# Gate and up as seven half-size products: a SwiGLU feed-forward recast with Strassen's scheme on one Trainium2 core

## The chip, the core and the metric

One core of a Trainium2 chip. It has a matrix engine (TensorE, PE in the profile; PEld is its loading of weights), a vector engine (VectorE, DVE), a scalar engine (ScalarE, ACT), a general engine (GpSimd, POOL), a queue that here only issues transfers (SyncE, SP), and 16 DMA engines. Each engine runs its own program in order and waits on semaphores that the others raise. On-chip memory is SBUF (128 partitions); products are summed in PSUM banks of 512 fp32 columns. The metric is device microseconds of one launch, the median of the runs.

## The reference, cut to what matters

One decoder layer in fp32 for 1024 prompt rows and 32 sample rows, with model width D = 1024 and a hidden width of 2816:

```python
x = x + rmsnorm(mix, p['g_mix_post'])            # mixers: state-space and windowed attention
c = cross_attend(rmsnorm(x, p['g_x_pre']), mem_k, mem_v, p['w_xq'], p['w_xo'])
x = x + rmsnorm(c, p['g_x_post'])
hf = rmsnorm(x, p['g_ffn_pre'])
f = (jax.nn.silu(hf @ p['w_gate']) * (hf @ p['w_up'])) @ p['w_down']
x = x + rmsnorm(f, p['g_ffn_post'])
```

Prompt and samples share every weight of the feed-forward. `w_gate` and `w_up` are 1024 x 2816, `w_down` is 2816 x 1024.

## The kernel before, in words

**Split products.** A large product is made from three TensorE matmuls a k-tile of 128. Each operand is split in two parts: ScalarE copies it in a rounded format (hi) and VectorE subtracts that copy from the original (lo). TensorE then sums hi·hi, hi·lo and lo·hi in PSUM. Small products, among them those of the 32 samples in cross-attention, are plain fp32.

**Feed-forward (`build_ffn`).** The 1056 rows go in three groups of 384, 384 and 288 columns (nine tiles of 128 rows, the last with the 32 samples). For a group the normed rows, transposed, lie in `x_hi` and `x_lo`. Its 60 units (`UNITS`): 44 of gate and up (22 gate, 22 up, alternating), each of 8 k-tiles x 3 = 24 matmuls against 128 weight columns, then 16 units of down, two per output tile, each of 11 k-tiles x 3 = 33 matmuls. So each weight is loaded, and split, three times.

For each unit SP loads 128 columns of weight into one of four slots `raw` (L2623 and L2627, behind `lo_done` of the unit four before). ScalarE makes the hi (`hi`, L2668), VectorE the lo (`lo`, L2740), each into one of two slots and two units ahead. In gate and up ScalarE takes the gate's silu from bank 0 (L2690), VectorE multiplies it by up's bank 1 (L2758), and the product is split into `a_hi` (ScalarE, L2694) and `a_lo` (VectorE, L2762), which stay in SBUF for down. Down sums in banks 2 and 3, and ScalarE copies each output tile to `ot` (L2702).

**Norms around it.** After a group's down its rows are turned back (`post` on TensorE, L2848), eight transposes of 128 a tile; ScalarE squares and sums (L2729), GpSimd makes the root (`stat`, L2643 to L2648), VectorE scales (L2790) and adds to x (L2793), and SP stores (L2610). The norm ahead of the next group is made the same way during down (`pre`, L2713 to L2784, transposes at L2838). The posts of group g - 1 stand among the first gate units of group g. Those of the last group stand alone at the end. All x rows stay in SBUF.

**What stands ahead of it (`build_cross`).** Cross-attention ends with a stage `o2`, the last 8 panels of its output projection (`panel`, 24 matmuls of 288 columns each, L2403), each also split by ScalarE (L2170) and VectorE (L2274) and evicted by ScalarE (L2178). A hand-written order sets norm tasks at numbered places between panels, for the three tiles of the feed-forward's first group: `prea` (square, norm), `preb` (turn, copy as hi, subtract as lo), `post`, and `ahead`, the hi and lo of the first two weights:

```python
stage("o2", {(0, 0): [("prea", "f", 0)], (0, 2): [("post", "o", 3)], (1, 3): [("preb", "f", 0)],
             (2, 0): [("prea", "f", 1)], (2, 2): [("post", "o", 4)], (3, 3): [("preb", "f", 1)],
             (4, 0): [("prea", "f", 2)], (4, 2): [("post", "o", 5)], (5, 3): [("preb", "f", 2)],
             (7, 1): [("ahead", 0)], (7, 3): [("ahead", 1)]})
```

Of the kernel before, what the change touches and what calls it, by code (L numbers as in the profile page):

```python
# [1766 lines left out]
PARTS = {"w": 4, "x": 3, "o": 3, "f": 3}  # L1767
# [15 lines left out]
def walk(do):  # L1783
# [102 lines left out]
    for j in range(8):  # L1886
# [5 lines left out]
                 (7, 1): [("ahead", 0)], (7, 3): [("ahead", 1)]})  # L1892


def build_cross(nc, keep, io, xm, x_first, ot_last, next_hi, next_lo, shared, ffn_raw, ffn_hi, ffn_lo, ident, spent, panels):

    ctx = ExitStack()
    with ctx:
# [10 lines left out]
        ot = [ot_last, xm[:, 0, :].rearrange("p (k n) -> p k n", n=384), sb("ots", [P, KT, 288])]  # L1909
        in_raw, in_hi, in_lo = ffn_raw[:].rearrange("p s k n -> p (s k n)"), shared[0], shared[1]  # L1910
# [9 lines left out]
        zero = in_lo[:, 2 * D:2 * D + P]  # L1920
        pTs = (in_lo[:, 2 * D + P:2 * D + 5 * P].rearrange("p (k n) -> p k n", k=4), sb("pt", [P, 4, P])[:])
        hn = sb("hn", [P, D])
        gain = sb("gain", [P, 2, D])
        tmp = sb("tmp", [P, D])
        mhalf = sb("mhalf", [P, 2])
        mstat = sb("stat", [P, 4, 2])
        mstat2 = sb("stat2", [P, 4, 1])
        mx = sb("mx", [P, 2, 4])
        nb = sb("nb", [P, 2, 4])
        rsum = sb("rsum", [P, 2, 4])  # L1930
        ri = sb("ri", [P, 2, 4])
        smx, snb, srs, sri = (sb(n, [P, 1]) for n in ("smx", "snb", "srs", "sri"))
# [46 lines left out]
        def turn_free(u):  # L1979

            if u < 0:
                return S["memout_done"], CREDIT
            kind, t = before[u]
            if kind == "k":
                return S["memout_done"], ready(t)
            if kind == "s":
                return (S["oplo_done"], ready(part_of("o2", 2))) if t else (S["spt_done"], ready(0))
            if kind.startswith("post"):
                return S["used"], ready(norms["post", kind[4], t])
            return S["oplo_done"], ready(part_of(f"{kind}{t // 3}", t % 3))  # L1990
# [17 lines left out]
        ffn_full = raw_full + [mem_full]  # L2008
        ffn_base = [raw_count(n) for n in sorted(range(NPANELS - NRAW, NPANELS), key=lambda n: n % NRAW)] + [32]
# [8 lines left out]
        def _(sp):  # L2018
# [43 lines left out]
            sp.wait_ge(S["pT_done"], ready(7))  # L2062
            for u in range(4):
                name = "w_up" if u % 2 else "w_gate"
                sp.wait_ge(S["lo_done"], ready(NPANELS - NRAW + min(u, 2)))
                sp.dma_start(ffn_raw[:, u, 0:KT], io[name][:, P * (u // 2):P * (u // 2) + P].rearrange("(k p) n -> p k n", p=P))\
                    .then_inc(ffn_full[u], 16)
# [96 lines left out]
        def _(act):  # L2164
# [91 lines left out]
            def ffn_hi_first(u):  # L2256
                if u == 0:
                    act.wait_ge(S["turn_done"], ready(turn["s", 1]))
                    act.wait_ge(S["sc_done"], ready(15))
                    act.wait_ge(S["ptm_done"], ready(2))  # L2260
                act.wait_ge(ffn_full[u], ffn_base[u] + 16)
                act.activation(ffn_hi[:, u, 0:KT], ffn_raw[:, u, 0:KT], ACT.Copy).then_inc(S["hi_done"], 1)
# [6 lines left out]
        def _(dve):  # L2269
# [39 lines left out]
            def preb(s, t):  # L2309
                name, c = f"{s}{t // 3}", t % 3  # L2310
                sl, cols = slot_of(name), slice(P * c, P * c + P)
                dve.wait_ge(S["ophi_done"], ready(part_of(name, c)))
                dve.tensor_tensor(op_lo[sl][:, :, cols], pair[2][:].rearrange("p (k n) -> p k n", k=KT),
                                  op_hi[sl][:, :, cols].bitcast(F32), ALU.subtract).then_inc(S["oplo_done"], 1)
# [208 lines left out]
        return dict(raw_full=list(zip(ffn_full, ffn_base)), hi_done=S["hi_done"], lo_done=S["lo_done"])  # L2523


def build_ffn(nc, keep, io, xm, x_first, ot, x_hi, x_lo, raw, w_hi, w_lo, begun, ident):

    ctx = ExitStack()
    HK = FT // 2
    GUP = 2 * FT
    DOWN = 2 * KT
    UNITS = GUP + DOWN
    with ctx:
        def sb(name, shape, dt=F32):
            return ctx.enter_context(nc.sbuf_tensor("f_" + name, shape, dt))
# [378 lines left out]
```

## Time and profile before

| | |
|---|---|
| median of 3 runs | 1712.2 us (1711.99 to 1714.44) |
| profiled execution, span | 1711.1 us, mean granted clock 0.986 |
| busy: PE / PEld / DVE / ACT / POOL | 1634.2 / 1552.2 / 908.0 / 749.9 / 240.6 us |
| moved by DMA | 226.29 MB, 132 GB/s over the span |

Times of the profile are microseconds from the start of the span (us), or ns where marked. A row of the timeline is: start, duration, engine, line of the kernel, operation, out<-in by the program's names, shape, count. Matmuls overlap in the engine's pipeline, so the spacing of their starts, not the duration in the row, is what each costs a stream. The granted clock is 1.00 at 2.4 GHz and 0.50 at 1.2 GHz.

### The profile page before, as it was taken

The page shows a single profiled execution, that of the slowest core. Times are in us where ns is not written, and L with a number is a line of the kernel's source. Part 1 is how long each engine was busy: PE and PEld are TensorE (multiplying, and loading weights), DVE is VectorE, ACT ScalarE, POOL GpSimd, SP SyncE. Part 2 cuts the span into 40 slices and gives each one's busy share as a digit, 9 for nine tenths or more (in the row PEclk, how much of TensorE's full clock was granted, in tenths as well). Part 3 has the DMA queues.
Part 4 walks back from the last instruction along what each step waited for, and adds up shares of the span by engine and source line. Part 5 has one row for each costly group of instructions (what it writes and reads, how often), then busy time and mean ns, then how long its engine had stood idle before and what let it go on. Part 6 is the DMA issues. An engine that isn't in the chain of part 4 may idle for free. (4 is left out here: it accounts for less than half of the span.)

```text
span 1711.1 us, 27754 instructions
## 1 busy us (share of the span) xinstructions
PE 1634.2 (96%) x10741; PEld 1552.2 (91%) x10741; DVE 908.0 (53%) x1161; ACT 749.9 (44%) x1355; POOL 240.6 (14%) x319
## 2 busy tenths in 40 slices
PE   7999999998989989999999999999999999999996
PEld 7988888887769989999788999999999999999996
DVE  3578879986545755334454444433544443455533
ACT  4556656765334544333353333332333333344432
POOL 2013325433101111222310000000000000000000
PEclk9999999999989999999999999999999999999998
DMA  6533333334539444443536444543354443365651
GB/s 187 134 111 79 75 111 87 87 120 140 162 84 281 119 136 124 148 136 111 184 113 172 123 123 124 153 125 98 105 168 125 132 136 115 110 188 169 181 168 48
DMA packets 383827, 226.29 MB, mean 132 GB/s; under 512 B 34915, under 2 KB 373967, under 8 KB 383714
## 3 DMA queue, kind: packets, MB, share of 16 engines
q1 hardware_dynamic: 379122, 208.19, 42.4%
q0 software_dynamic: 4608, 16.78, 2.8%
q8 instruction: 64, 1.05, 0.3%
q14 instruction: 33, 0.27, 0.1%
HBM read 215.88 MB, written 10.07 MB: 132 GB/s over the span
## 5 line engine op out<-in xcount | busy, mean ns | idle before, releaser
L2740 DVE TENSOR_TENSOR ffn_lo<-ffn_raw,ffn_hi 128x1024 fp32r<-128x1024 f32 (+1 forms) x178 | 237.3, 1333 | 360.1 <-ACT ffn_hi L2668 360.1
L2807 PE MATMUL f_bank<-next_hi,ffn_hi 128*128 128x384 f32 (+1 forms) x1056 | 342.9, 325 | 10.1 <-DVE ffn_lo L2740 8.4
L2807 PE MATMUL f_bank<-next_lo,ffn_hi 128*128 128x384 f32 (+1 forms) x1056 | 342.2, 324 | 0.0
L2807 PE MATMUL f_bank<-next_hi,ffn_lo 128*128 128x384 f32 (+1 forms) x1056 | 342.1, 324 | 0.0
L2668 ACT ACTIVATE ffn_hi<-ffn_raw 128x1024 fp32r<-128x1024 f32 (+1 forms) x178 | 203.3, 1143 | 232.6 <-PE f_bank L2807 232.6
L2807 PEld LDWEIGHTS f_bank<-next_hi,ffn_hi 128*128 128x128 f32 x1056 | 199.7, 189 | 11.3 <-issue 9.2
L2807 PEld LDWEIGHTS f_bank<-next_hi,ffn_lo 128*128 128x128 f32 x1056 | 199.7, 189 | 0.0
L2807 PEld LDWEIGHTS f_bank<-next_lo,ffn_hi 128*128 128x128 f32 x1056 | 199.6, 189 | 0.0
L2807 PE MATMUL f_bank<-f_ahi,ffn_hi 128*128 128x384 f32 (+1 forms) x528 | 171.0, 324 | 0.2 <-DVE ffn_lo L2740 0.2
L2807 PE MATMUL f_bank<-f_ahi,ffn_lo 128*128 128x384 f32 (+1 forms) x528 | 170.4, 323 | 0.0
L2807 PE MATMUL f_bank<-f_alo,ffn_hi 128*128 128x384 f32 (+1 forms) x528 | 170.4, 323 | 0.0
L980 PE MATMUL bank<-next_hi,panel_hi 128*128 128x384 f32 (+1 forms) x432 | 149.9, 347 | 1.6 <-DVE panel_lo L744 1.3
L980 PE MATMUL bank<-next_hi,panel_lo 128*128 128x384 f32 (+1 forms) x432 | 139.7, 323 | 0.0
L980 PE MATMUL bank<-next_lo,panel_hi 128*128 128x384 f32 (+1 forms) x432 | 139.6, 323 | 0.0
L2274 DVE TENSOR_TENSOR panel_lo<-panel_raw,panel_hi 128x1024 fp32r<-128x1024 f32 x62 | 80.9, 1305 | 101.1 <-ACT panel_hi L2170 101.0
L744 DVE TENSOR_TENSOR panel_lo<-panel_raw,panel_hi 128x1024 fp32r<-128x1024 f32 x65 | 83.6, 1287 | 58.4 <-ACT panel_hi L558 58.2
L2690 ACT ACTIVATE f_sg<-f_bank 128x384 f32<-128x384 f32 (+1 forms) x66 | 30.6, 464 | 160.5 <-PE f_bank L2807 160.5
L2807 PEld LDWEIGHTS f_bank<-f_ahi,ffn_hi 128*128 128x128 f32 x528 | 99.2, 188 | 0.5 <-DVE ffn_lo L2740 0.5
L558 ACT ACTIVATE panel_hi<-panel_raw 128x1024 fp32r<-128x1024 f32 x66 | 69.8, 1058 | 68.0 <-PE bank L980 65.2
L2807 PEld LDWEIGHTS f_bank<-f_alo,ffn_hi 128*128 128x128 f32 x528 | 99.3, 188 | 0.0
L2807 PEld LDWEIGHTS f_bank<-f_ahi,ffn_lo 128*128 128x128 f32 x528 | 99.2, 188 | 0.0
L2403 PE MATMUL b_bank<-next_hi,panel_hi 128*128 128x384 f32 x256 | 93.4, 365 | 2.3 <-ACT xm L1468 2.3
(469 smaller groups left out, 3186.8 us busy)
## 6 DMA issues: line engine op xcount, KB each, us to landing
ffn_raw<-w_gate SPq DMA_DIRECT2D x66, 512.0 KB, 3.8
ffn_raw<-w_up SPq DMA_DIRECT2D x66, 512.0 KB, 3.9
ffn_raw<-w_down SPq DMA_DIRECT2D x48, 704.0 KB, 4.6
panel_raw<-w_in SPq DMA_DIRECT2D x108, 256.0 KB, 3.3
panel_raw<-w_xq SPq DMA_DIRECT2D x24, 512.0 KB, 3.9
panel_raw<-w_xo SPq DMA_DIRECT2D x24, 512.0 KB, 4.1
ffn_raw<-cache_mem_k POOLq DMA_DIRECT2D x16, 512.0 KB, 4.8
ffn_raw<-cache_mem_v POOLq DMA_DIRECT2D x16, 512.0 KB, 4.5
```

Source lines behind the costliest of these rows:

```text
L558: act.activation(weights(w_hi, h_hi, n), raw[:, s3], ACT.Copy).then_inc(S["hi_done"], 1)
L744: dve.tensor_tensor(weights(w_lo, h_lo, n), raw[:, s3], weights(w_hi, h_hi, n).bitcast(F32), ALU.subtract)\
L980: mm_ = pe.matmul(bank[s2][:, 0:w], a[:, s2, k, :], b[:, k, 0:w], start=(k == 0 and m == 0), stop=(k == KT - 1 and m == 2))
L2274: dve.tensor_tensor(w_lo[:, (n + 1) % 2], raw[:, (n + 1) % NRAW], w_hi[:, (n + 1) % 2].bitcast(F32), ALU.subtract).then_inc(S["lo_done"], 1)
L2403: ins = pe.matmul(bank[n % 2][:, 0:w], a[:, (n + 1) % 2, k, :], b[sl][:, k, 0:w], start=(k == 0 and m == 0), stop=(k == KT - 1 and m == 2))
L2668: act.activation(w_hi[:, s % 2, 0:kt], raw[:, s, 0:kt], ACT.Copy).then_inc(hi_done, 1)
L2690: act.activation(sg[:, s // 2, 0:w], bank[0][:, 0:w], ACT.Silu).then_inc(S["silu_done"], 1)
L2740: dve.tensor_tensor(w_lo[:, s % 2, 0:kt], raw[:, s, 0:kt], w_hi[:, s % 2, 0:kt].bitcast(F32), ALU.subtract)\
L2807: ins = pe.matmul(out, a[:, s % 2, k, :], b[:, k0 + k, 0:w], start=(first and k == 0 and m == 0), stop=(last and k == kt - 1 and m == 2))
```

## The change

The feed-forward is written anew, and the places of many buffers with it; the mixers and cross-attention's arithmetic stay.

**Gate and up.** The prompt's 1024 rows are two halves of 512 (top and bottom), the model width two halves of 4 k-tiles, and 256 columns of a weight two halves of 128. So 256 weight columns are one 2 x 2 block product, and it is made with seven block products in place of eight. A *pair* is 256 columns of `w_gate` (even) or `w_up` (odd): 22 pairs, 11 hidden blocks of 256. Each product is 4 k-tiles x 3 = 12 split matmuls of 512 columns:

- operands of rows, made once ("forms", each split in hi and lo): A11, A12 (top rows, low and high half of the width), A22 (bottom, high), S1 = A21 + A22, S2 = S1 - A11, S3 = A11 - A21, S4 = A12 - S2;
- operands of weights, made by VectorE for each pair: T1 = b12 - b11, T2 = b22 - T1, T3 = b22 - b12, T4 = T2 - b21; these and b11, b21, b22 are split in hi and lo, into a ring of four slots;
- sums from PSUM: t1 = P1 copied by ScalarE, u2 = t1 + P6, u3 = u2's bank with P7 added to it, plus t1; C11 = P1 + P2 in one bank, C22 = u3 + P5, C21 = u3 - P4, C12 = u2 + P3, where P5 and P3 (and P6 and P7) use one bank each.

ScalarE takes the gate's silu in two instructions (512 and 1536 columns), VectorE multiplies in two (`am1`, `am3`). A finished block (1 MB) is stored to DRAM (`a_rows`). P1 and P2 of pairs 0 to 3 need top rows alone and are run first; between them stand, by a table, the posts and norms of the bottom rows, their turning and the making of the forms.

**Samples.** The 32 sample rows are taken out of the groups: for each pair eight plain fp32 products of 256 columns with 32 weights, on four column groups, and two small ones that sum over those; in down eight (or six) such products of 128 columns behind every second unit of the first half.

**Down.** For each half of 512 rows, 8 output tiles of 22 k-tiles in 6 units (4, 4, 4, 4, 3, 3): 96 units, 1056 matmuls. The hidden blocks of a half come from DRAM into three slots (`held`) and are split into the places of the forms; the second half's during the first half's last tiles. Norms of the top rows stand among the second half's units, those of the bottom rows at the end. The x rows go to DRAM (`x_rows`) and come back for the last sum, into two slots (`xrow`).

**Cross-attention.** `o2` turns a fourth tile (the top half has four), and each of the four is copied twice by ScalarE: as `xT`, from which the forms are made, and as hi.

The core of the diff:

```diff
-PARTS = {"w": 4, "x": 3, "o": 3, "f": 3}
+PARTS = {"w": 4, "x": 3, "o": 3, "f": 4}
-                 (7, 1): [("ahead", 0)], (7, 3): [("ahead", 1)]})
+                 (6, 0): [("prea", "f", 3)], (7, 1): [("ahead", 0)], (7, 2): [("preb", "f", 3)], (7, 3): [("ahead", 1)]})
...
+                act.activation(F["xT"](t), pair[2][:].rearrange("p (k n) -> p k n", k=KT), ACT.Copy).then_inc(xT_done, 1)
+                act.activation(F["A_hi"][:, :, P * t:P * t + P], pair[2][:].rearrange("p (k n) -> p k n", k=KT), ACT.Copy)\
...
+            for t in range(6):
+                sp.wait_ge(S["x_done"], ready(posts["o", t]))
+                sp.dma_start(F["x_rows"][t], xt(t)).then_inc(x_stored[t // 3], 16)
...
+PRODUCTS = ("P1", "P6", "P2", "P7", "P5", "P4", "P3")
+FORM_OF = dict(P1="A11", P6="S2", P2="A12", P7="S3", P5="S1", P4="A22", P3="S4")
+FORM_ORDER = ("A22", "S1", "S3", "S2", "S4")
+EARLY = 4
+SEQUENCE = [(p, q) for p in range(EARLY) for q in ("P1", "P2")]
+SEQUENCE += [(p, q) for p in range(PAIRS) for q in PRODUCTS if p >= EARLY or q not in ("P1", "P2")]
+POSTS = (0, 1, 2, 3, 8, 4, 5, 6, 7)
+POST_AT = {6 * KT + a: q for q, a in enumerate((0, 1, 3, 5, 7))}
+HEAD = {
+    0: (("weight", 2), ("weight", 3), ("post", 6), ("post", 7), ("norm", 4)),
+    1: (("weight", 4),),
+    2: (("post", 8), ("weight", 5), ("norm", 6)),
+    3: (("turn", 4), ("weight", 6), ("norm", 5), ("form", 4)),
+    4: (("turn", 6), ("weight", 7), ("norm", 8)),
+    5: (("turn", 5), ("form", 6), ("norm", 7)),
+    6: (("form", 5), ("turn", 8)),
+    7: (("turn", 7), ("form", 7), ("weight", 8), ("weight", 9), ("weight", 10)),
+}
...
+def held_free(h, i):
+    if h == 0:
+        return AT[PAIRS - 1, ("P1", "P6", "P2", "P7", "P5", "P4")[i // 2]]
+    return NG + 6 * (KT - 1) + (0, 0, 1, 1, 2, 2, 3, 3, 4, 5, 5)[i]
... on SP
+            for i in range(3):
+                load_held(0, i)
+            load_down(0)
+            load_down(1)
+            for i in range(3, 10):
+                load_held(0, i)
+            load_down(2)
+            load_down(3)
+            store_hidden(PAIRS // 2 - 1)
+            load_held(0, 10)
... on GpSimd, in form_pool
+                pool.tensor_tensor(s_at["S2"][:], s_at["S1"][:], x[:, 0:4], ALU.subtract).then_inc(S["fp_done"], 1)
+                pool.tensor_tensor(s_at["S4"][:], x[:, 4:8], s_at["S2"][:], ALU.subtract).then_inc(S["fp_done"], 1)
... on ScalarE
+                act.activation(ring_hi[:, n % RING], src, ACT.Copy).then_inc(S["hi_done"], 1)
+                act.activation(a[:, k], held[:, x % 3], ACT.Copy).then_inc(S["ahi_done"], 1)
... on VectorE, combine (T1 to T4) and out (u2, u3, C22, C21, C12, am3)
+                    dve.tensor_tensor(tw["T1"][:], b12, b11, ALU.subtract).then_inc(S["t_done"], 1)
+                    dve.tensor_tensor(u2[:], t1_of(p)[:], bank[1][:], ALU.add).then_inc(S["out_done"], 1)
+                    dve.tensor_tensor(u3[:], t1_of(p)[:], bank[1][:], ALU.add).then_inc(S["out_done"], 1)
+            for s in range(2 * EARLY, NG + 2):
+                if s <= NG:
+                    out(s - 1)
+                ...
+                if s + 4 < NG:
+                    combine(s + 4)
+                if s < NG:
+                    lo(s + 3)
+                for i in range(PAIRS // 2):
+                    if s - 1 == (held_free(0, i) if i < PAIRS // 2 - 1 else NG):
+                        split(0, i)
... on TensorE, product and the sample products
+                elif q == "P7":
+                    after(pe, "out_done", 5 * p)
+                for k in range(4):
+                    for m, (w, f) in enumerate(((ring_hi, f_hi), (ring_hi, f_lo), (ring_lo, f_hi))):
+                        ins = pe.matmul(bank[b][:], w[:, n % RING, k, :], f[:, k, :], start=(opens and k == 0 and m == 0),
+                                        stop=(k == 3 and m == 2), skip_group_check=True)
+                for k in range(KT):
+                    c = NS * (k % 4)
+                    ins = pe.matmul(y_bank[c:c + NS, 0:256], xs[:, k, :], raw[p % 2][:, k, :], start=(k < 4), stop=(k >= 4), skip_group_check=True)
```

## Rows read from the trace of the kernel before

**Rows 1.** The page's first part: busy us of each engine, share, instructions.
```profile
PE 1634.2 (96%) x10741; PEld 1552.2 (91%) x10741; DVE 908.0 (53%) x1161; ACT 749.9 (44%) x1355; POOL 240.6 (14%) x319
```

**Rows 2.** Timeline of SP's queue at the start of the feed-forward's block.
```profile
905.23 0.34 SPq L2603 DMA_DIRECT2D xm<-g_ffn_pre  x1
```

**Rows 3.** Windows: stretch, its us, busy PE, PEld, DVE, ACT, POOL, PEclk, DMA, GB/s.
```profile
905.20:1692.50 787.30, 777.93 (x4872) 775.91 (x4872) 336.54 (x340) 283.13 (x370) 13.97 (x31) 1.00 0.46 136
1692.50:1711.10 18.60, 3.17 (x26) 2.59 (x24) 7.53 (x6) 3.75 (x7) 2.21 (x6) 0.67 0.17 64
```

**Rows 4.** Timeline of PE: matmuls of 512 (fp32), 256 and 384 columns (split).
```profile
114.94 1.88 PE L1062 MATMUL bank<-k_rr,c_slow 128*128 128x512 f32 x4
...
402.09 0.28 PE L1142 MATMUL bank<-next_lo,next_hi 128*128 128x256 f32 x1
...
402.93 0.28 PE L1142 MATMUL bank<-panel_hi,next_lo 128*128 128x256 f32 x1
...
999.96 0.34 PE L2807 MATMUL f_bank<-next_hi,ffn_hi 128*128 128x384 f32 x1
...
1009.32 0.34 PE L2807 MATMUL f_bank<-next_hi,ffn_hi 128*128 128x384 f32 x1
```

**Rows 5.** Timeline of PE: transposes and 32-row products inside streams of split matmuls.
```profile
576.51 1.04 PE L2411 MATMUL b_pair<-ident,ffn_raw 128*128 128x128 f32 x8
...
686.12 0.64 PE L2492 MATMUL b_bank<-ffn_raw 128*32 128x128 f32 x16
...
809.13 0.34 PE L2403 MATMUL b_bank<-next_hi,panel_lo 128*128 128x384 f32 x1
809.40 0.64 PE L2511 MATMUL b_bank<-ffn_raw 128*32 128x256 f32 x8
...
810.25 0.34 PE L2403 MATMUL b_bank<-next_lo,panel_hi 128*128 128x384 f32 x1
```

**Rows 6.** Timeline of ACT after the last matmul: the last eviction, a Square, its read-out.
```profile
1692.68 0.41 ACT L2702 ACTIVATE ot_last<-f_bank 128x288 f32<-128x288 f32 x1 [7.12 <-PE f_bank L2807]
1694.27 1.02 ACT L2729 ACTIVATE f_tmp<-f_pair 128x1024 f32<-128x1024 f32 x1 [1.18 <-PE f_pair L2848]
1695.19 0.19 ACT L2729 ACTIVATION_READ_ACCUMULATOR f_tmp<-f_pair 128x1 f32 x1
```

**Rows 7.** Groups by line and form: busy us, mean ns; idle before, releaser.
```profile
L2740 DVE TENSOR_TENSOR ffn_lo<-ffn_raw,ffn_hi 128x1024 fp32r<-128x1024 f32 x130 | 159.3, 1225 | 210.2 <-ACT ffn_hi L2668 210.2
L2668 ACT ACTIVATE ffn_hi<-ffn_raw 128x1024 fp32r<-128x1024 f32 x130 | 137.3, 1057 | 153.3 <-PE f_bank L2807 153.3
...
L2790 DVE SCALAR_TENSOR_TENSOR f_tmp<-f_pair,f_stpost,xm 128x1024 f32<-128x1024 f32 x12 | 15.4, 1284 | 25.4 <-POOL f_stpost L2648 25.4
...
L2762 DVE TENSOR_TENSOR f_alo<-f_sg,f_ahi 128x384 f32 x32 | 17.6, 551 | 0.0
...
L525 POOL TENSOR_TENSOR k_state<-k_state,d_decay 128x512 f32<-128x512 f32 x8 | 9.7, 1211 | 16.6 <-PE bank L1097 16.6
...
L660 ACT ACTIVATE k_pt<-bank 128x512 f32<-128x512 f32 x16 | 9.5, 596 | 8.5 <-PE bank L1078 8.4
```

**Rows 8.** Transfers: buffers, count, KB each, median us to landing; last row 1690 to 1712.
```profile
ffn_raw<-w_gate SPq DMA_DIRECT2D x66, 512.0 KB, 3.8
...
xm<-x_prompt SPq DMA_DIRECT2D x13, 512.0 KB, 5.2
...
p_mem_k<-a_proj SPq DMA_DIRECT2D x1, 1024.0 KB, 5.2
...
y_prompt<-xm SPq DMA_DIRECT2D x2, 512.0 KB, 2.9
```

**Rows 9.** Windows, as rows 3, around a wait of TensorE in the feed-forward.
```profile
1214.50:1217.50 3.00, 0.80 (x5) 0.51 (x4) 2.96 (x4) 1.06 (x1) 0.00 (x0) 1.00 0.00 0
1217.60:1220.90 3.30, 3.30 (x12) 3.30 (x12) 1.67 (x3) 0.52 (x1) 0.00 (x0) 0.50 0.62 177
```

**Rows 10.** Timeline of PE in `o2`: a matmul behind idle time.
```profile
880.11 0.37 PE L2403 MATMUL b_bank<-b_ophi,panel_hi 128*128 128x288 f32 x1 [0.49 <-issue]
```

More of the change, by code:

```diff
@@ L2630, in _, with load_first, load, store_hidden @@
-            store(2)
-            sp.wait_ge(stored, 16 * 9)
+            def load_first(p):
+                sp.dma_start(first(p), F["columns"](p)[:, 0:P].rearrange("(k p) n -> p k n", p=P)).then_inc(first_full[p % 2], 16)
+            def load(p):
+                sp.dma_start(raw[p % 2][:], F["columns"](p).rearrange("(k p) n -> p k n", p=P)).then_inc(raw_full[p % 2], 16)
+            def store_hidden(i):
+                after(sp, "am1", i)
+                after(sp, "am3", i)
+                sp.dma_start(F["a_rows"][i], sg[i % 2][:]).then_inc(a_stored[i % 2], 16)
@@ L2660, in _ @@
+            none = lambda i: None
+            do = dict(post=lambda t: stat("post", t - 6, "scaled_done"), norm=lambda t: stat("pre", NORMS.index(t), "hn_done"), form=form_pool,
+                      turn=none, weight=none)
+            for s in range(2 * EARLY):
+                head(s, do)
+            for q in range(9):
+                stat("post", 3 + q, "scaled_done")
         @block.scalar
         def _(act):
[L2662 to L2668 removed]
@@ new lines, in post_down @@
+            def post_down(q):
+                r = group_rows(POSTS[q])
+                after(act, "postT", 3 + q)
+                after(act, "postms", 2 + q)
+                act.activation(sq_out[0:r], pair[q % 2][0:r], ACT.Square, accum_out=st["post"][0:r, 0:1]).then_inc(S["postsq"], 1)
+            do = dict(post=post, norm=norm, turn=turn, form=form_hi, weight=weight)
+            for s in range(2 * EARLY):
+                if s:
+                    evict(s - 1)
+                head(s, do)
@@ new lines, in _ @@
+            do = dict(post=post, norm=norm, turn=lambda t: None, form=form_lo, weight=weight)
+            for s in range(2 * EARLY):
+                head(s, do)
+            for s in range(2 * EARLY, NG + 2):
+                if s <= NG:
+                    out(s - 1)
+                p, q = SEQUENCE[s - 2]
+                if q == "P3" and not is_gate(p):
+                    sample_up(p)
+                if s + 4 < NG:
+                    combine(s + 4)
+                if s < NG:
+                    lo(s + 3)
+                for i in range(PAIRS // 2):
+                    if s - 1 == (held_free(0, i) if i < PAIRS // 2 - 1 else NG):
+                        split(0, i)
@@ new lines, in _ @@
+            none = lambda i: None
+            do = dict(post=post, turn=turn, norm=none, form=none, weight=none)
+            for s in range(NG):
+                if s < 2 * EARLY:
+                    head(s, do)
+                product(s)
+                p, q = SEQUENCE[s]
+                if q == "P4":
+                    sample(p)
+                elif q == "P3":
+                    sample_sum(p)
+            for u in range(NU):
+                if u in POST_AT:
+                    post_down(POST_AT[u])
+                unit(u)
+                if u % 2 and u < 6 * KT:
+                    sample_down(u)
@@ L2853, in build_ffn @@
+            for q in range(5, 9):
+                post_down(q)
         scope.close()
```

909 lines of the change are left out of this document (612 added, 297 removed).

## The prediction

> **What bounds the kernel now.** I read the page's busy line first: TensorE's matmuls are busy for 1634 of 1711 us and no other engine for more than 53% [rows 1]. The stretches by stage come next. The feed-forward's block begins with its first transfer at 905.2 [rows 2] and its last matmul ends at 1692.5, which is 787.3 us; 18.6 us of tail follow [rows 3]. Inside, matmuls fill 777.9 of it and VectorE 336.5 [rows 3]. So in this block time is matmul starts times their spacing, plus a little for transposes and waits, and the change replaces the whole block. Its question is whether the columns it saves outweigh the waits that a less even program brings.
>
> **Spacing.** In steady streams of split matmuls (hi, lo) one starts every 173.3 ns at 384 columns (54 steps in 9.36 us) and every 120 ns at 256 (7 steps in 0.84 us) [rows 4]. The 128 columns between them cost 53.3 ns, 2.4 columns a ns, and 13.3 ns a matmul stay whatever the width. So 512 columns take 213.3 + 13.3 = 226.7 ns. The only 512-column products of the trace are plain F32, where a pass runs at 1.2 columns a ns: four take 1.88 us, and less the last one's latency (0.34 - 0.17 of the 384-column rows) that is 428 ns a pass, 426.7 and hardly 2 more [rows 4]. I take 226.7, since the split form at two widths is nearer to it than another form is; 213.3 + 2 = 215.3 is the other bound.
> The Trainium skill ("TensorE: Matmul & The Clock Gate", section Back-to-back issue gap) gives columns over 2.4 plus 2.5 ns for a lone matmul at full clock. At 384 columns that would be 162.5 against the 173.3 of the row, so the trace does not bear it out for these operands; by it the block's 2904 wide matmuls would take 626.7 us instead of 658.3.
>
> **The new block, term by term (us).**
> *Head, 49.* Eight products (P1 and P2 of pairs 0 to 3) cover the making of operands for tokens 512 to 1023. TensorE needs 8 x 12 x 0.2267 = 21.8, and 8 sets of eight transposes at 8 x 0.109 = 0.87 (x8 in 1.04 [rows 5], less 0.17 of latency): 28.8 together. ScalarE has 36 copies of 512 columns (6 weights, 4 t1, 2 early C11, 4 A22, 20 form parts) at 0.60 = 21.5, and 8 Squares of 1.02 + 0.19 [rows 6]: 31.2. VectorE has 28 form operations and 6 weight lows at 0.69 (on the line between 0.55 at 384 and 1.23 at 1024 columns), 3 posts of 1.28 + 1.23, 5 norms of 1.28 and T1 to T3: 39.4 [rows 7]. All queues are in order and hand to each other: for each token tile ScalarE copies A22, VectorE makes S1 and S3, GpSimd S2 and S4 (1.21 each [rows 7]), ScalarE five his, VectorE five los. Following the HEAD table with these durations: tile 8's residual sum ends at 14.8 (ScalarE's Square of tile 6 stands behind it, and behind that the t1 copy for which P2 of pair 1 waits); the four forms end at 26, 36, 43 and 48; then T1, T2, the hi and the lo of P6 stand between, so the first P6 starts at 51, or 49 since neighbours on one engine overlap by some 0.1. Bounds: 42 (VectorE's own work after the first stat chain) and 56 (each of some 45 hand-overs 0.15 dearer).
> *Other products.* 20 x 7 + 14 - 8 = 146 remain of 22 x 7 = 154: 146 x 12 x 0.2267 = 397.2. Behind them hide, per pair, seven los, four T sums and five PSUM sums (0.69) and on average 1.25 of silu products, 12.3 on VectorE, and about 8 on ScalarE, against 20.7 of TensorE. Each bank reused waits for one sum with a product of 2.72 between, so I cost these sums at nothing; late by one wait of 1 us a pair they would cost 22.
> *P7 of pairs 0 to 3, 4.0.* Here P7 follows P6 directly in bank 1 and waits for u2: 0.15 of latency, 0.69, 0.15, four times.
> *Samples in gate and up, 36.7.* Four F32 products of 256 columns with 32 weights a piece, run on four column groups in two passes, put 810.25 - 809.13 - 2 x 0.173 = 0.77 into a stream [rows 5]. Eight have two passes more, of 0.22: 1.22. The two sums over groups are four weight-bound passes of 0.11. 22 x 1.67.
> *Down, 239.4:* 96 units, 1056 matmuls. *Its samples, 18.7:* 24 calls at 0.78; eight F32 products of 128 columns last the same 0.64 as the set above [rows 5].
> *Gate to down, 12.5.* Hidden rows go to DRAM and come back through three held slots: eleven splits of ScalarE 1.06 and VectorE 1.23 beside the last pair's work. A load needs 3.8 (as the 512 KB of w_gate [rows 8]) and starts only when the split three before is done. In VectorE's order two splits stand before u2, u3 and the P5 sum. With these numbers P7 waits 2.3 and P3 4.1. Block 10 then needs the P3 sum, am3 (1.8), a store of 1 MB (5.2, as p_mem_k [rows 8]), a load of 3.8, two split halves; down's unit 3 has its weight split queued behind that on both engines and waits 6.7. Sum 13.1, less overlaps. Bounds 7 and 20.
> *Half border, 10.8.* The same reload for rows 512 to 1023, from the end of unit 42: ScalarE's eviction of output tile 7 stands behind split 8, which ends at 17.7, while TensorE is through at 13.0; 5.4 with latencies. Then four sets of transposes (3.5) and the sample rows' sum, four F32 passes (1.9). Bounds of the wait 3 and 10.
> *Clock, 5.* After 3 us with 0.80 of matmuls at 1214.5 the granted clock reads 0.50, 1.2 GHz, for the next 3.3 us, where 12 matmuls ran instead of 19 [rows 9]: 1.6 lost. Head's end, two of the waits at gate to down, and the half border can each bring that; I take three. Bounds 0 and 9.
> The Trainium skill (same page, section Why this matters for your kernels) says idle stretches between bursts put TensorE back to its lower clock; the trace agrees, with 0.50 behind that wait, and this speaks against a change that adds waits.
> Sum: 49 + 397.2 + 4 + 36.7 + 239.4 + 18.7 + 12.5 + 10.8 + 5 = 773.3, against 787.3: -14.0.
>
> **Outside the block.** *Cross-attention's last stage, +6.* Each preb now copies the tile twice on ScalarE (1.06 more [rows 7]) ahead of the eviction and the next hi; TensorE already waits for the weight's lo there (0.49 idle at 880.11 [rows 10]), so three times 1.1 shows; the fourth tile adds 0.9 of transposes, and at the end its two copies and split end some 1.8 later than the weights' los did. Bounds 3 and 8. The stores of six x tiles stand on SP behind the first weights and in front of load_first(2), which is needed only for product 4.
> *Tail, +2.4.* Before: 18.6 from the last matmul's end [rows 3], three posts, each Square behind the sum before it [rows 6]. After: four posts 2.6 apart (VectorE 1.28 + 1.23, Square no longer waits for the sum), but the last two tiles of x come from DRAM into slots that must be stored first. The second post ends 9.1 after the last matmul; store 2.9 [rows 8], load 3.8, sum 1.23, store 2.9 and the hand-overs end at 21.0. Bounds 1 and 6.
> **Sum** -14.0 + 6 + 2.4 = -5.6: a span of 1705.5. The profiled execution's span is 1711.1 and the median of the runs 1712.2, 1.1 more, which I add: 1706.6.
>
> **Rivals.**
> 1. *Held loads land late (slower).* If a held load takes as long as the x_prompt tiles, 5.2 [rows 8], instead of 3.8: three generations of slots in a row at each border, and the last block's load, pay it: 7 us for each us, 9.8 for 1.4: 1716. It decides (over 1715.6, 0.2%) from 5.1 us a load. For it: down's weights share the queues then. Against: w_gate's 3.8 is a median under such traffic. 0.25.
> 2. *Queues hide more.* Head 42, gate to down 7, half border 3, clock 2: 1689. For it: every engine alone needs less than 42 in the head. Against: the chain ScalarE, VectorE, GpSimd, ScalarE, VectorE runs four times. 0.22.
> 3. *VectorE late in steady state:* 22 us, 1729. For it: in-order sums, T's and los on one queue. Against: 12.3 of 20.7. 0.06.
> 4. *The 13.3 ns shrink to 2 at 512 columns:* 2904 x 11.3 ns = 33, 1674. For it: the F32 pass. Against: constant at 256 and 384. 0.05.
>
> **How the numbers follow.** The forecast, 1698 to 1715, has 0.42. About 0.2%, 3.4 us, is what a measurement of this kernel tells from no change. Faster holds 4, 2 and 0.25 of the forecast's 0.42 (below 1708.8): 0.52. The rest of the forecast is no change: 0.17. Rivals 1 and 3 are slower: 0.31. Since both signs have much, the forecast's own range is 1698 to 1715; for 8 in 10, 1688 to 1726, which leaves out 3, 4 and the ends of the bounds.
>
> **What would show it.** In the changed profile: starts of wide matmuls 0.227 apart; the first P6 49 after the block's first transfer; no wait of TensorE from pair 4 to pair 20; waits of 2.3, 4.1 and 6.7 around the last pair and down's unit 3, and 5.4 before the second half, with DVE and ACT splits as releasers; 0.50 clock behind them; a tail of 21. A first P6 after 58, held loads over 5 us, or VectorE over 90% busy between would make it wrong upwards; spacing of 0.216 downwards.

## The result and the profile after

The changed kernel takes 1753.18 us (median of 4 runs, 1750.09 to 1758.32), a ratio of 1.0232 to before, with a 95% interval of 1.0209 to 1.0255. The forecast was 1706.6 within 1688 to 1726, and slower had a chance of 0.31. So the prediction was wrong, by 46.6 us. A fourth execution of the kernel before took 7490.56 us and is not in the ratio.

The line of the page's first part:

```profile
PE 1628.2 (93%) x9681; PEld 1372.6 (78%) x9681; DVE 970.2 (55%) x1375; ACT 727.0 (41%) x1419; POOL 256.0 (15%) x331
```

and windows by stretch (its us; busy PE, PEld, DVE, ACT and POOL with their numbers of instructions; granted clock, DMA share, GB/s). In order they are the head, the other products, down's first half, its second half and the tail.

```profile
909.20:963.60 54.40, 37.09 (x160) 29.40 (x161) 44.70 (x51) 30.83 (x56) 20.27 (x29) 0.83 0.26 87
963.60:1424.30 460.70, 451.69 (x2192) 349.54 (x2192) 261.05 (x381) 140.87 (x232) 0.00 (x0) 0.99 0.26 86
1424.30:1589.80 165.50, 145.41 (x890) 109.20 (x890) 47.10 (x65) 44.48 (x77) 0.00 (x0) 0.94 0.39 120
1589.80:1730.00 140.20, 133.85 (x559) 105.54 (x557) 42.21 (x56) 36.97 (x63) 4.58 (x10) 0.96 0.34 105
1730.00:1753.00 23.00, 5.00 (x32) 4.16 (x32) 10.03 (x8) 5.06 (x9) 4.90 (x8) 0.65 0.42 137
```

TensorE issues a tenth fewer matmuls than before [rows 1] and is hardly less busy. The block's last matmul ends at 1729.97. I count the block from 909.2: that is 4.0 us after the 905.2 of before, as TensorE's first work in the block (909.87) is 4.0 after that of before (905.87). By this count the block grew from 787.3 [rows 3] to 820.8 us. Two kinds of loss stand in these lines. In the second stretch TensorE is nearly full (451.7 of 460.7) and still 16.4 us over the forecast (397.2 + 4.0 + 36.7 and the waits of 2.3 and 4.1 make 444.3): the stream itself is dearer. In the head and in down it idles, and there the clock is below 1.00.

The spacing, in the timeline of PE, 12 steps of one steady stretch of down:

```profile
1640.08 0.40 PE L3238 MATMUL f_bank<-f_S2lo,ring_hi 128*128 128x512 f32 x1
...
1642.89 0.39 PE L3238 MATMUL f_bank<-A_lo,ring_hi 128*128 128x512 f32 x1
```

2.81 us in 12 steps are 234.2 ns, and that is also the mean over all steady steps of the block (234.3 in down). The forecast was 226.7.

The term-by-term account (us; measured from the starts of matmuls in the trace, the steps at the half clock counted apart). A step at the half clock takes 427 ns; here are the starts of five such steps, 2.13 us together:

```profile
1419.81 0.63 PE L3200 MATMUL f_bank<-f_S4lo,ring_hi 128*128 128x512 f32 x1
...
1421.94 0.63 PE L3200 MATMUL f_bank<-f_S4hi,ring_hi 128*128 128x512 f32 x1
```

| term | forecast | measured |
|---|---|---|
| cross-attention's last stage (first work of the block 905.87, now 909.87) | +6 | +4.0 |
| head, 909.2 to the first P6 at 963.62 | 49 | 54.4 |
| 146 products | 397.2 | 146 x 12 x 0.2342 = 410.3 |
| P7 of pairs 0 to 3 | 4.0 | 3.8 |
| samples in gate and up | 36.7 | 22 x 1.64 = 36.1 |
| gate to down: P7, P3, unit 3 | 12.5 | 1.0 + 4.8 + 5.8 = 11.6 |
| down, 1056 matmuls | 239.4 | 247.4 |
| its samples | 18.7 | 18.2 |
| half border: wait, transposes, samples' sum | 10.8 | 14.3 + 6.2 = 20.5 |
| waits in units 57 and 59 | 0 | 3.2 + 3.1 = 6.3 |
| half clock outside the head, 46 steps of 427 ns | 5 | 46 x 0.19 = 8.7 |
| tail, over before's 18.6 | +2.4 | +4.4 |

The block's measured terms (without cross-attention's stage and the tail) make 817.3 of 820.8; 3.5 stay unassigned, among them steps in which the clock changed. Five terms carry the error: spacing +22 (2904 x 7.5 ns, 0.7 of it in the head), half border +9.7, x rows (the waits in units 57 and 59) +6.3, head +5, clock +4.

Where TensorE waited ahead of the last P3, in front of down's unit 3, at the half border and in front of units 57 and 59, and for whom (timeline of PE):

```profile
1419.24 0.77 PE L3200 MATMUL f_bank<-f_S4hi,ring_hi 128*128 128x512 f32 x1 [4.78 <-DVE f_uc L3104]
...
1439.61 0.80 PE L3238 MATMUL f_bank<-f_S3hi,ring_hi 128*128 128x512 f32 x1 [5.80 <-DVE ring_lo L3039]
...
1588.30 1.94 PE L3257 MATMUL f_pair<-ident,f_ot 128*128 128x128 f32 x8 [14.29 <-ACT f_ot L2953]
...
1623.43 0.50 PE L3238 MATMUL f_bank<-f_S3hi,ring_hi 128*128 128x512 f32 x1 [3.18 <-DVE ring_lo L3039]
...
1633.29 0.50 PE L3238 MATMUL f_bank<-f_S1hi,ring_hi 128*128 128x512 f32 x1 [3.14 <-DVE ring_lo L3039]
```

The releasers are a sum, a weight's lo and an eviction, all short; the question is what stood ahead of them in their queues. For the 14.3 us the timeline of SP shows it:

```profile
1538.63 30.90 SPq L2719 DMA_DIRECT2D f_raw_d<-w_down  x6
1569.62 1.19 SPq L2706 DMA_DIRECT2D f_held<-a_rows  x2
1574.11 0.37 SPq L2719 DMA_DIRECT2D f_raw_d<-w_down  x1
1574.57 11.91 SPq L2706 DMA_DIRECT2D f_held<-a_rows  x6
```

and that of ACT, whose split at 1574.90 had to wait for the load issued at 1569.62:

```profile
1562.62 1.05 ACT L2868 ACTIVATE f_S2hi<-f_held 128x1024 fp32r<-128x1024 f32 x1
1574.90 1.06 ACT L2868 ACTIVATE f_S2hi<-f_held 128x1024 fp32r<-128x1024 f32 x1 [11.24 <-DMA f_held<-a_rows]
```

The first slot was free from 1562.1 on, when the first split's lo ended. The load for it was issued at 1569.6, since SP stood in front of a weight load until unit 45's sample products had freed that weight's slot; the third slot's load stood behind one more weight load (1574.11). For units 57 and 59 the timeline of DVE shows it: its last sums wait for x rows that SP loads into two slots behind stores, and the weights' los stand behind these sums.

```profile
1610.24 1.23 DVE L3140 TENSOR_TENSOR f_xrow<-f_xrow,f_scaled 128x1024 f32<-128x1024 f32 x1 [4.98 <-DMA f_xrow<-x_rows]
1611.39 1.29 DVE L3039 TENSOR_TENSOR ring_lo<-f_raw_d,ring_hi 128x512 fp32r<-128x512 f32 x2
1612.59 1.28 DVE L3136 SCALAR_TENSOR_TENSOR f_scaled<-f_pair,f_stpost,f_gain_f 128x1024 f32<-128x1024 f32 x1
1621.55 1.23 DVE L3140 TENSOR_TENSOR f_xrow<-f_xrow,f_scaled 128x1024 f32<-128x1024 f32 x1 [7.68 <-DMA f_xrow<-x_rows]
1622.69 1.15 DVE L3039 TENSOR_TENSOR ring_lo<-f_raw_d,ring_hi 128x512 fp32r<-128x512 f32 x2
```

In the head, VectorE's subtractions are not all of one length (DVE's timeline, then POOL's, of the second tile of forms):

```profile
941.24 0.68 DVE L3078 TENSOR_TENSOR f_s<-xT,f_pair 128x512 f32<-128x512 f32 x1
941.84 1.41 DVE L3082 TENSOR_TENSOR f_A22lo<-f_a,f_A22hi 128x512 fp32r<-128x512 f32 x1
943.16 1.78 DVE L3082 TENSOR_TENSOR f_S1lo<-f_s,f_S1hi 128x512 fp32r<-128x512 f32 x1
944.86 0.68 DVE L3082 TENSOR_TENSOR f_S3lo<-f_s,f_S3hi 128x512 fp32r<-128x512 f32 x1
```

```profile
941.40 1.28 POOL L2810 TENSOR_TENSOR f_s<-f_s,xT 128x512 f32<-128x512 f32 x1 [2.00 <-DVE f_s L3077]
942.77 1.62 POOL L2815 TENSOR_TENSOR f_s<-xT,f_s 128x512 f32<-128x512 f32 x1
```

The two that are long (1.41 and 1.78 where 0.69 was forecast) are the two that overlap GpSimd's sums, and each ends 0.55 us after a sum of GpSimd's does; so it is in all four tiles. The Trainium skill ("SBUF — State Buffer", section Who interferes with whom) says that a VectorE instruction with two inputs in SBUF contends with a GpSimd instruction that reads SBUF. The trace agrees: both of these los have two SBUF inputs, while the sum at 941.24, which has one of its two in PSUM, keeps its 0.68. The prediction had not drawn on that rule.

### The profile page after: what moved, and what is told of

The parts are those of the page before. It is cut to its first block and busy times, and to the rows that moved or that the text cites. A ratio compares the mean times of both kernels' runs of the same rounds, so it can differ in the third digit from the quotient of the medians.

```text
span 1753.0 us, 25294 instructions
## 1 busy us (share of the span) xinstructions
PE 1628.2 (93%) x9681; PEld 1372.6 (78%) x9681; DVE 970.2 (55%) x1375; ACT 727.0 (41%) x1419; POOL 256.0 (15%) x331
## 5 line engine op out<-in xcount | busy, mean ns | idle before, releaser
L980 PEld LDWEIGHTS bank<-next_hi,panel_hi 128*128 128x128 f32 x432 | 82.1, 190 | 12.3 <-issue 8.6
L2414 PE MATMUL b_bank<-b_ophi,panel_hi 128*128 128x288 f32 (+1 forms) x256 | 83.9, 328 | 4.1 <-issue 4.1
L2414 PE MATMUL b_bank<-next_lo,panel_hi 128*128 128x384 f32 x256 | 87.2, 341 | 0.0
L2414 PE MATMUL b_bank<-next_hi,panel_lo 128*128 128x384 f32 x256 | 87.2, 341 | 0.0
L980 PEld LDWEIGHTS bank<-next_lo,panel_hi 128*128 128x128 f32 x432 | 82.3, 190 | 1.7 <-issue 1.4
L980 PEld LDWEIGHTS bank<-next_hi,panel_lo 128*128 128x128 f32 x432 | 82.0, 190 | 0.0
L3200 PE MATMUL f_bank<-A_hi,ring_hi 128*128 128x512 f32 x176 | 74.1, 421 | 7.9 <-ACT f_t L2923 7.9
L2414 PE MATMUL b_bank<-b_ophi,panel_lo 128*128 128x288 f32 (+1 forms) x256 | 77.9, 304 | 0.0
L2414 PE MATMUL b_bank<-b_oplo,panel_hi 128*128 128x288 f32 (+1 forms) x256 | 77.9, 304 | 0.0
L3200 PE MATMUL f_bank<-A_hi,ring_lo 128*128 128x512 f32 x176 | 71.4, 406 | 0.0
```

What stands on the lines that cost most here:

```text
L980: mm_ = pe.matmul(bank[s2][:, 0:w], a[:, s2, k, :], b[:, k, 0:w], start=(k == 0 and m == 0), stop=(k == KT - 1 and m == 2))
L2414: ins = pe.matmul(bank[n % 2][:, 0:w], a[:, (n + 1) % 2, k, :], b[sl][:, k, 0:w], start=(k == 0 and m == 0), stop=(k == KT - 1 and m == 2))
L3200: ins = pe.matmul(bank[b][:], w[:, n % RING, k, :], f[:, k, :], start=(opens and k == 0 and m == 0), stop=(k == 3 and m == 2), skip_group_ ...
```

## The experiments

**Width (one run).** Some output tiles of down leave out columns of their rows; two more send every second matmul to another bank, whose sum is left out.

```diff
+                cols = {1: 504, 2: 496, 3: 480, 4: 448, 5: 416, 6: 400, 11: 508, 13: 384}.get(KT * h + j, 512)
+                turns = KT * h + j in (10, 12)
...
+                        odd = turns and (3 * k + m) % 2
+                        to = bank[3] if odd else b
+                        ins = pe.matmul(to[:, 0:cols], w[:, n % RING, k, :], a, ...
```

> In down some output tiles use fewer columns of their 512 rows (504, 496, 480, 448, 416, 400 in the first half; 508 and 384 in the second), so that the other columns of these tiles are left out; two more tiles (10 and 12) send every second matmul to another PSUM bank, whose sum is dropped. Read: the spacing of matmul starts in each tile. After showed 234.3 ns at 512 columns where 226.7 was forecast. Theory 1, only the full width pays more: columns / 2.4 + 13.3 below it, that is 223.3 at 504, 213.3 at 480, 200.0 at 448, 173.3 at 384. Theory 2, a slope from 384 on (0.476 ns a column through the two measured points): 230.5 at 504, 219.0 at 480, 203.8 at 448, 188.6 at 416. Theory 3, successive sums into one bank hold each other up: the tiles that alternate between banks fall to 226.7 or below; under theories 1 and 2 they stay at 234.3. If the new buffers are the cause and not the width, 384 columns take over 173.3 here.

Four of the widths in the timeline of PE, first and last of 12 starts each (the 512 columns are those of a tile that alternates between banks):

```profile
1674.96 0.34 PE L3242 MATMUL f_bank<-f_S2hi,ring_hi 128*128 128x384 f32 x1
...
1676.86 0.34 PE L3242 MATMUL f_bank<-f_S2hi,ring_lo 128*128 128x384 f32 x1
...
1488.98 0.38 PE L3242 MATMUL f_bank<-f_S2hi,ring_hi 128*128 128x480 f32 x1
...
1491.37 0.38 PE L3242 MATMUL f_bank<-f_S2hi,ring_lo 128*128 128x480 f32 x1
...
1505.39 0.36 PE L3242 MATMUL f_bank<-f_S2hi,ring_hi 128*128 128x448 f32 x1
...
1507.59 0.36 PE L3242 MATMUL f_bank<-f_S2hi,ring_lo 128*128 128x448 f32 x1
...
1629.36 0.40 PE L3242 MATMUL f_bank<-f_S2hi,ring_hi 128*128 128x512 f32 x1
...
1631.94 0.39 PE L3242 MATMUL f_bank<-f_S2hi,ring_lo 128*128 128x512 f32 x1
```

11 steps in 1.90 us are 172.7 ns at 384 columns, in 2.20 they are 200.0 at 448, in 2.39 they are 217.3 at 480 and in 2.58 they are 234.5 at 512. Means over a tile's steady steps, and what is left after columns / 2.4:

| columns | 384 | 400 | 416 | 448 | 480 | 496 | 504 | 508 | 512 | 512, two banks |
|---|---|---|---|---|---|---|---|---|---|---|
| ns | 173.4 | 182.5 | 187.0 | 200.3 | 217.0 | 224.2 | 227.5 | 233.3 | 234.2 | 234.3 |
| left | 13.4 | 15.9 | 13.6 | 13.6 | 17.0 | 17.5 | 17.5 | 21.6 | 20.9 | 20.9 |

Two banks change nothing, so theory 3 falls, and 384 columns keep their 173.4, so it is not the buffers. A straight line (theory 2) misses 448 by 3.5 ns. Theory 1 holds at 384, 416 and 448 and fails from 480 on, and by some 2.5 ns at 400: the part that "stays whatever the width" stays only at some widths, and from 480 on it grows in steps. What in the chip makes the steps, these runs do not show.

**Order of SP's queue (4 runs).**

```diff
-                if n == 26:
-                    for i in range(3, 5):
+                if n == 25:
+                    for i in range(3, 6):
                         load_held(1, i)
-                if n == 27:
-                    for i in range(5, PAIRS // 2):
+                if n == 26:
+                    for i in range(6, PAIRS // 2):
```

> Only the order of SP's queue at the half border is changed: the loads of held blocks 3 to 5 of the second half stand one weight load earlier, and those of 6 to 10 ahead of the next one. Theory 1, the held loads were late because SP waited in front of them for a weight slot (issued at 1569.6, slots free from 1562.1): the wait of 14.3 us before the second half falls to 5 to 7, and the time by 8 to 10 us, to about 1744. Theory 2, the loads are late because they take 5.6 us instead of 3.8 among the weights: the wait falls by under 3 us.

Measured 1745.38 (ratio to before 1.0181, 1.0164 to 1.0198), 7.8 less than after. The ratios here and below are to the kernel before as it ran beside each group of experiments, with medians of 1716.0 for this and the two that follow, 1714.2 for the next three and 1713.7 for the last. The differences between medians of two groups can therefore be off by some 4 us; by the ratios this one is 8.7. In the timelines of SP, and then of PE, of this run:

```profile
1561.00 2.24 SPq L2706 DMA_DIRECT2D f_held<-a_rows  x3
```

```profile
1578.09 1.94 PE L3257 MATMUL f_pair<-ident,f_ot 128*128 128x128 f32 x8 [6.30 <-ACT f_ot L2953]
```

The loads are issued at 1561 to 1563, and the wait is 6.3 in place of 14.3, near the 5.4 of the prediction, while a held load still lands after 4.7 us in the median (5.2 in after). So SP's order made up 8 of the 14.3, and theory 2 falls.

**Six slots for x rows (4 runs).**

```diff
-        xrow = [at(f"xrow{n}", [P, D], RAW + 8 * D + 4 * D * n) for n in range(2)]
+        xrow = [at(f"xrow{n}", [P, D], o) for n, o in enumerate((RAW + 8 * D, RAW + 12 * D, RAW + 16 * D, R2 + 8 * D, GAIN, GAIN + 4 * D))]
...
                     store(n - 30)
-                    load_rows(n - 28)
+                if 40 <= n <= 42:
+                    load_rows(n - 34)
```

> x rows come back into six slots instead of two, the first six loaded at the start of down, the other three in the middle of the second half. Theory 1, VectorE's queue stood behind x rows (4.98, 7.68 and 6.52 us) and with it the weights' lows: TensorE's waits of 3.2 and 3.1 us in units 57 and 59 go, most of the half-clock stretches behind them go too (some 3 us), and the tail falls from 23.0 to about 19: 12 us less, about 1741. Theory 2, four posts on VectorE in eight units are too much anyway: the waits stay in part, less than 5 us are won, nearly all in the tail.

Measured 1739.39 (1.0138, 1.0121 to 1.0155), 13.8 less. The window behind the border, in after and in this run, and that of the tail in this run, columns as above:

```profile
1589.90:1640.00 50.10, 43.78 (x175) 33.46 (x174) 21.66 (x24) 15.44 (x26) 4.58 (x10) 0.90 0.42 137
...
1590.20:1640.00 49.80, 49.80 (x220) 39.09 (x219) 24.68 (x28) 17.22 (x30) 4.70 (x10) 0.98 0.42 133
...
1719.40:1738.30 18.90, 5.84 (x33) 4.81 (x32) 10.04 (x8) 5.06 (x9) 5.68 (x8) 0.64 0.27 111
```

TensorE, busy for 43.8 of 50.1 us at a clock of 0.90 in after, is now busy in all of that window at 0.98, and the tail is 18.9 as expected. Theory 1 holds; four posts in eight units are not too much for VectorE.

**S2 and S4 on VectorE (4 runs).**

```diff
-                pool.tensor_tensor(s_at["S2"][:], s_at["S1"][:], x[:, 0:4], ALU.subtract).then_inc(S["fp_done"], 1)
+                dve.tensor_tensor(s_at["S2"][:], s_at["S1"][:], x[:, 0:4], ALU.subtract).then_inc(S["fp_done"], 1)
...
-                pool.tensor_tensor(s_at["S4"][:], x[:, 4:8], s_at["S2"][:], ALU.subtract).then_inc(S["fp_done"], 1)
+                dve.tensor_tensor(s_at["S4"][:], x[:, 4:8], s_at["S2"][:], ALU.subtract).then_inc(S["fp_done"], 1)
```

> The two sums of each form that GpSimd made (S2 and S4) are made by VectorE, GpSimd does only the statistics. Theory 1, GpSimd's sums (1.29 and 1.62 us) slow VectorE's subtractions that run beside them (1.41 and 1.78 us instead of 0.69): the subtractions return to 0.69 each, the first P6 starts 3 to 7 us earlier, about 1748. Theory 2, the head is bound by VectorE's amount of work: eight more operations of 0.69 make it 2 to 5 us longer.

Measured 1751.84 (1.0221, 1.0203 to 1.0239): by the median alone not told from after. The timeline of DVE tells the theories apart:

```profile
939.35 0.69 DVE L3081 TENSOR_TENSOR f_s<-f_s,xT 128x512 f32<-128x512 f32 x1
940.07 0.69 DVE L3086 TENSOR_TENSOR f_s<-xT,f_s 128x512 f32<-128x512 f32 x1
940.68 0.68 DVE L3090 TENSOR_TENSOR f_A22lo<-f_a,f_A22hi 128x512 fp32r<-128x512 f32 x1
941.28 0.68 DVE L3090 TENSOR_TENSOR f_S1lo<-f_s,f_S1hi 128x512 fp32r<-128x512 f32 x1
```

The two los are back at 0.68, and from the first product to the first P6 (here 911.66 to 959.44) it is 47.8 us in place of 51.2, although VectorE has eight operations more; the four later runs that keep this edit have 47.8 to 48.6 there, and the three others that lack it 50.5 to 51.4. In after the two ends are

```profile
912.38 0.77 PE L3200 MATMUL f_bank<-A_hi,ring_hi 128*128 128x512 f32 x1
...
963.62 0.77 PE L3200 MATMUL f_bank<-f_S2hi,ring_hi 128*128 128x512 f32 x1 [4.59 <-DVE ring_lo L3034]
```

Theory 1 holds for the head. There GpSimd's help cost 3.4 us more than it brought; the medians do not show it.

**The three together (4 runs).**

> The last three edits together (order of SP's queue, six slots for x rows, S2 and S4 on VectorE). Theory 1, they take away different waits, so their gains add up: 7.8 and 13.8 by the medians of the single runs and 3.5 by the start of the first P6, from 1753.2 to about 1728. Theory 2, the two at the half border and behind it lie on one chain (what the border gives, VectorE's posts take back): 1733 or more.

Measured 1733.48 (1.0118, 1.0101 to 1.0135), 19.7 less than after, though the profiled execution's span, 1728.7, is 24.3 less. TensorE's waits in it are those of the single edits (5.9 before the second half, none in units 57 and 59), so they don't return as other waits on TensorE. The median is where theory 2 put it, and the trace shows what theory 1 said. Part of the gap lies ahead of the block, where no edit reaches: in this profile the first wide matmul starts at 916.1, in after's at 912.4. The granted clock is 0.86 from 598 to 623 us and 0.84 from 855 to 866 here, in after's profile 0.93 and 1.00; the width run, whose program up to the block is the same, starts at 916.3. From the first wide matmul to the end this run is 28.0 us shorter than after, by the same measure the single edits are 11.8, 16.0 and 4.9 shorter, 32.7 in all. So most of the gains add up; the 4.7 us that do not stay open.

**Later splits (10 runs).** ScalarE's and VectorE's order, each:

```diff
+SPLIT_AFTER = ("P1", "P1", "P6", "P2", "P7", "P7", "P5", "P4", "P3")
...
-                    if s - 1 == (held_free(0, i) if i < PAIRS // 2 - 1 else NG):
+                    if s - 1 == AT[PAIRS - 1, SPLIT_AFTER[i]]:
...
                 prepare(NG + u + 3)
+                if u in (0, 2):
+                    split(0, 9 + u // 2)
```

> As the run with three edits, and the eleven splits of held blocks at gate to down stand later in ScalarE's and VectorE's queues: the one of block 9 behind the preparing of down's unit 3, that of block 10 behind unit 5's, the others spread over the last pair. Theory 1, TensorE's waits of 4.8 (before the last P3) and 5.8 us (before unit 3) are those of instructions queued behind splits that wait for a transfer: both fall below 1, with some half-clock time, 10 to 12 us less than the run with three edits. Theory 2, the held loads themselves set the time: the waits move to units 2 to 5, which then wait for the splits, and less than 4 us are won.

Measured 1718.22 (1.0025, 1.0012 to 1.0039), 15.3 less than the run with three edits. The same stretch of 30 us around the end of gate and up, first in the run with three edits, then in this one (windows):

```profile
1412.00:1442.00 30.00, 20.05 (x99) 14.82 (x98) 15.46 (x19) 8.91 (x13) 0.00 (x0) 0.83 0.69 237
```

```profile
1404.00:1434.00 30.00, 29.75 (x176) 22.15 (x175) 19.19 (x24) 12.87 (x17) 0.00 (x0) 1.00 0.81 270
```

20 us of matmuls at 0.83 became 29.75 at 1.00, with the same loads through the same three slots, and the waits of 4.5 and 5.4 us that the run with three edits has in that stretch are gone. So theory 1 holds: the waits were those of short instructions behind splits. Of the 15.3, 10.3 lie between the first wide matmul (912.7 here) and the end, as theory 1 had it; the rest is the later start of the run with three edits and what else changes from run to run.

**Samples of down once a tile (12 runs).** 22 products in one call, six slots for down's weights, four for x rows, and the sample tile's norm later.

```diff
-                for k in range(k0, k0 + kt):
-                    r = NS * (k % 4)
+                for k in range(FT):
+                    r, c = NS * (k % 4), k // 8
...
-                if u % 2 and u < 6 * KT:
+                if u % 6 == 5 and u < 6 * KT:
```

> As the run before it, and the sample rows' products of down are made once an output tile (22 products in one call, 8 calls) in place of 24 calls of 8 or 6; for that the weights of down have six slots in place of four, and x rows four (the sample tile's norm later). Theory 1, a call costs some 0.35 us for going over to 32-row products and back, and 0.107 for each round of four: 8 calls of 0.99 in place of 24 of 0.78, 10.8 us less; with theory 1 of the run before it that is about 1707, below the kernel before (1713 to 1716). Theory 2, the products and not the changing over are the cost: less than 3 us are won.

Measured 1712.19 (0.9985, 0.9973 to 0.9997), 6.0 less. A call in PE's timeline:

```profile
1498.76 0.39 PE L3253 MATMUL f_bank<-f_A22hi,ring_lo 128*128 128x512 f32 x1
1499.08 1.50 PE L3264 MATMUL f_bank<-f_raw_d,f_as 128*32 128x128 f32 x44
...
1500.85 0.40 PE L3253 MATMUL f_bank<-A_lo,ring_hi 128*128 128x512 f32 x1
```

It puts 1500.85 - 1498.76 - 2 x 0.234 = 1.62 into the stream; I had said 0.99. The mechanism was right and the price of a round wrong: the 0.107 was that of one pass, and a round is two (x44 for 22 products). 0.35 + 6 x 0.214 = 1.63, and 8 x 1.62 in place of 24 x 0.76 saves 5.3. Some of it goes again: without the calls behind units 1 and 3 TensorE reaches unit 5 before block 10's split is done and waits 2.2 us there (at 1428.45), which the run before does not. The 6.0 of the medians is thus no exact measure of the calls.

**Five held slots for the second half (6 runs).**

```diff
-        held = at("held", [P, 3, 2, 512], OTL)
+        held = [at(f"held{n}", [P, 2, 512], o) for n, o in enumerate((OTL, OTL + 4 * D, OTL + 8 * D, HN, TMP))]
...
+        held_slot = lambda h, i: i % 5 if h else i % 3
```

> As the run with samples once a tile, and for the second half the hidden blocks come back through five held slots (two of them where the norm's scratch lies, which is not in use there) in place of three. Theory 1, the 6.4 us that TensorE still waits before the second half are the chain of a freed slot, a load of some 5 us and a split, four times in a row; with five slots it is two and a half times, and the wait falls below 2, with some half-clock time: 5 to 7 us less, about 1706, which is below the kernel before by 0.3 to 0.6 per cent. Theory 2, ScalarE's and VectorE's splits (11 of 1.06 and 1.23) and the eviction behind them are the limit: the wait stays over 4, and less than 2 us are won.

Measured 1705.72 (0.9957, 0.9943 to 0.9971), 6.5 less (4.8 by the ratios), and 0.4% faster than the kernel before. The half border in PE's timeline:

```profile
1552.52 1.07 PE L3274 MATMUL f_pair<-ident,f_ot 128*128 128x128 f32 x8 [1.39 <-ACT f_ot L2958]
```

1.4 in place of 6.4 us, and no step at the half clock is left in down. The held loads took longer here than in after (6.0 us in the median, 5.2 there), and 5.0 of the wait went all the same: what counted was how many could be under way ahead.

## Why the prediction was wrong

**Spacing failed, and it is the largest part: 22 us.** The step is "13.3 ns a matmul stay whatever the width", drawn from 256 and 384 columns and carried to 512. The width run shows 13.4 to 13.6 at 384, 416 and 448 (15.9 at 400) and 20.9 at 512. The bounds of 215.3 and 226.7 both lay below the truth. The reason given for them, that plain fp32 passes of 512 cost hardly 2, spoke for less, and nothing of the trace of before spoke for more: its split matmuls of 288 columns start every 133.3 ns, which fits the 13.3 as well. With 234.2 the sum would have been 22 higher, 1729, just outside the range and slower.

**Half border failed: wait 14.3, forecast 5.4.** I let a held load start as soon as its slot was free. It started when SP had come past the weight load ahead of it, 7.5 us later. With only SP's order changed the wait was 6.3, so the chain of slots, loads and splits had been costed about right (with loads of 4.7 where 3.8 was forecast). The working follows ScalarE's and VectorE's queues there, and not SP's.

**x rows failed: 6.3 us of waits and 2 of tail, forecast nothing and 2.4 in the tail.** The stores and reloads were costed in the tail alone. In the second half the same two slots make VectorE wait, with the weights' los behind it.

**Head, 54.4 against 49.** The order of events held (a chain through ScalarE, VectorE and GpSimd, with TensorE idle for some 17 us). Mis-sized were 8 of VectorE's subtractions, 0.7 and 1.1 longer beside GpSimd. With GpSimd's sums made by VectorE the head is 3.4 less. That VectorE's amount of work alone sets the head is not shown: with eight operations more on it the head got shorter.

**Clock, 8.7 against 5 outside the head.** It follows the waits: three stretches were forecast, and there were six, behind the head, the last P3, units 3, 48, 57 and 59.

**Right were** gate to down (11.6 against 12.5, with P7, P3 and unit 3 at 1.0, 4.8 and 5.8 against 2.3, 4.1 and 6.7), the P7 of the early pairs, both sample terms, and the steady state: from pair 4 to pair 20 TensorE does not wait, and VectorE is not late. Gate to down was luck in part: the held loads of the last pair took 3.7 to 6.0 us where 3.8 was forecast, and the store of block 10 took 3.9 where 5.2 was. **Cross-attention's last stage** is no hit. It was 2 us cheaper, and not by the reasoning given. The idle 0.49 at 880.11, which the row puts down to no releaser and not to a weight's lo, is still 0.49 in after (at 879.96, and 0.49 and 0.50 in the two panels like it). The 4.0 us came mostly from the fourth tile's transposes, from waits of 0.14 to 0.28 ahead of sets of transposes that before does not have, and from 2.58 idle at the stage's end where before has 1.61.

**The rivals.** Rival 1 had its condition met (5.2 us a load, over its 5.1) and its direction right, but not its reason: 1745 came with loads of 4.7 and another order, 1705.7 with loads of 6.0 and more slots. Rivals 2 and 4 fell with the waits and the spacing, and rival 3 was not seen.

The waits, calls and run-to-run shifts between after and the last run make 47.5 us by the medians, from 1753.2 to 1705.7, without a change to the seven products. That this is close to the forecast is chance: the dearer spacing stays, and some waits that were forecast are gone too.

## What to carry to other kernels

A cost per matmul that is constant at two widths is not yet constant at a third; where a change rests on a new width, take the bound on the dear side too, and measure it first. When slots, loads and splits form a chain, follow it through the queue that issues the loads as well, and ask of each in-order queue which short instruction stands behind the one that waits: all but some 6 of the 47 us that were had back came from orders, slots and the choice of engine. A trick that saves a tenth of the matmul time (here 80 of 760 us: 2904 x 0.2343 against 1584 times 0.48, which is 2 x 0.1733 + 0.1333 for the three groups) pays for its own side costs first: samples apart 54, head and borders more.

## What the runs showed of the hardware that I had not expected

- Split matmuls start every 200.3 ns at 448 columns and every 234.2 at 512 (the width run): 2.24 and 2.19 columns a ns. At 512 nearly all steps lie between 230 and 238 ns, at 384 they are 173 or 174.
- At the half clock a split matmul of 512 columns takes 427 ns (after, behind the waits), 512 / 1.2 with nothing on top.
- VectorE's subtraction of 512 columns with both inputs in SBUF takes 1.4 to 1.8 us beside a GpSimd sum (after), 0.68 without (S2 and S4 on VectorE).
- Eight 32-row products on four column groups cost a stream 0.76 us (after), 22 cost 1.62 (samples once a tile). An estimate from these two: some 0.33 to 0.35 for changing over, and 0.21 for each round of four.
